# The value projection of a linear-attention mixer: 128 columns per head inside the loop, or 512 columns for four heads ahead of it

### Which function is being tuned?

```python
def _hgrn2_mixer(h, w_in, lb, out_gain, w_out):
    q, f_logit, i, g = jnp.split(h @ w_in, 4, axis=-1)
    log_f = jnp.log(lb + (1.0 - lb) * jax.nn.sigmoid(f_logit))
    k = (1.0 - lb) * jax.nn.sigmoid(-f_logit)
    ...
    _, o = lax.scan(_hgrn2_chunk, s0, (qc, kc, vc, gc))   # gated linear attention; vc is i, by heads
    o = _rmsnorm(o, out_gain).reshape(bsz, seq, A_HEADS * A_VAL_DIM)
    o = o * jax.nn.sigmoid(g.astype(jnp.float32))
    return o.astype(h.dtype) @ w_out
```

### What was edited?

The values' part of the weights is taken out of each head's projection. It comes in two segments of four heads each (values0, values1): for each of the 8 blocks of input channels, 4 weight tiles side by side move as 512 columns past 128 stationary tokens, into the four `acc` banks. values0 is computed before the first head's body, values1 inside it between the two rounds of scores of head 0; ScalarE scales and copies both into one buffer of all heads' values, and only then is `acc` cleared for the outputs. `hg_ex` moves into `tmp` to make room. A head in the loop then has 24 projection tiles where it had 32. VectorE's two value multiplications per head and the one-column copy ahead of each masked copy are gone. The loops over heads are written out. Unit sizes change with the tiles. The diff, at its core:

```diff
     def hgrn_proj(h):
         t = [("a_w_in", k, c * D + h * P) for k in range(KD) for c in (1, 0)]
-        return t + [("a_w_in", k, c * D + h * P) for c in (3, 2) for k in range(KD)]
+        return t + [("a_w_in", k, 3 * D + h * P) for k in range(KD)]
+
+    def hgrn_values(half):
+        return [("a_w_in", k, 2 * D + (4 * half + h) * P) for k in range(KD) for h in range(4)]
...
-            mixer(name, A_HEADS, hgrn_proj, lambda h: [("a_w_out", h, n * P) for n in range(KD)],
-                  (3, 11), (3, 14), (1, 8), closing=lambda p, o: p[:28] + o + p[28:])
+            add(name + ".proj0", 1, 2, 12, lambda i: hgrn_proj(0))
+            add(name + ".values0", 1, 2, 16, lambda i: hgrn_values(0))
+            add(name + ".proj1", 1, 1, 16, lambda i: hgrn_proj(1)[:16])
+            add(name + ".values1", 1, 2, 16, lambda i: hgrn_values(1))
+            add(name + ".gate1", 1, 1, 8, lambda i: hgrn_proj(1)[16:])
+            add(name + ".loop", A_HEADS - 3, 3, 11, lambda i: hgrn_proj(i + 2) + [("a_w_out", i, n * P) for n in range(KD)])
+            add(name + ".close", 1, 3, 11, lambda i: hgrn_proj(A_HEADS - 1)[:16] + [("a_w_out", A_HEADS - 3, n * P) for n in range(KD)]
+                + hgrn_proj(A_HEADS - 1)[16:])
+            for n in range(2):
+                add(f"{name}.out{n}", 1, 1, 8, lambda i, h=A_HEADS - 2 + n: [("a_w_out", h, n * P) for n in range(KD)])
...
-        rests_on_dve_too += [("hgrn.proj1", 2)]
+        rests_on_dve_too += [("hgrn.values0", 1)]
...
-                HG_V_VALUES.after(pe, i, "v")
-                nc.tensor.matmul(wk[:, 2, 0:SEQ], hg_v[:, 0:P], hg_st[:, 0:SEQ], start=True, stop=False, skip_group_check=True)
-                HG_P_O.done(nc.tensor.matmul(wk[:, 2, P:SEQ], hg_v[:, P:SEQ], hg_st[:, SEQ:384], start=False, stop=True,
+                pe.wait_ge(S("hgrn_values_read"), 2 + 2 * (i // 4))
+                v0, v1 = (hg_v[:, b * D + i * P:b * D + i * P + P] for b in range(TB))
+                nc.tensor.matmul(wk[:, 2, 0:SEQ], v0, hg_st[:, 0:SEQ], start=True, stop=False, skip_group_check=True)
+                HG_P_O.done(nc.tensor.matmul(wk[:, 2, P:SEQ], v1, hg_st[:, SEQ:384], start=False, stop=True,
                                              skip_group_check=True), "o")
 
             f_q = side_by_side(x_tiles(wk[:, 0, 0:SEQ], True), x_tiles(wk[:, 0, SEQ:512], False))
             gate_x = x_tiles(wk[:, 1, 0:SEQ], True)
-            token_x = x_tiles(lambda b: wk[:, 1, SEQ + b * P:SEQ + b * P + P], False, tokens=True)
+            def values_x(half):
+
+                def tile(k):
+
+                    def go(hi, lo):
+                        for b in range(TB):
+                            tok = slice(b * P, b * P + P)
+                            dst = acc[:, 2 * half + b, :]
+                            nc.tensor.matmul(dst, x_hi[:, k, tok], hi, start=(k == 0), stop=False, skip_group_check=True)
+                            nc.tensor.matmul(dst, x_hi[:, k, tok], lo, start=False, stop=False, skip_group_check=True)
+                            last = nc.tensor.matmul(dst, x_lo[:, k, tok], hi, start=False, stop=True, skip_group_check=True)
+                        return last
+                    return go
+                return [tile(k) for k in range(KD)]
 
             def first_body():
 
-                seg = proj_place("hgrn", 1)
                 HG_V_PREP.after(pe, 0, "q")
-                use_tiles(pe, *seg, 0, f_q, "hgrn_f_q_done", 15)
-                HG_V_VALUES.after(pe, 0, "gate")
-                use_tiles(pe, *seg, 16, gate_x)
+                use_tiles(pe, proj1, 0, 0, f_q)
                 HG_V_PREP.after(pe, 0, "scaled")
                 round_(0, 0)
-                use_tiles(pe, *seg, 24, token_x[:4])
+                use_tiles(pe, segs["hgrn.values1"], 0, 0, values_x(1), wide=4)
+                HG_V_GATE.after(pe, 0, "gate")
+                use_tiles(pe, segs["hgrn.gate1"], 0, 0, gate_x)
                 HG_V_PREP.after(pe, 1, "q")
                 across(0)
                 HG_V_GATHER.after(pe, 0, "a3")
                 round_(0, 1)
-                use_tiles(pe, *seg, 28, token_x[4:])
+                pe.wait_ge(S("hgrn_values_read"), 4)
+                pe_clear_acc(pe, "hgrn")
                 o(0)
 
             def body(i, closing=False):
...
-                HG_V_VALUES.after(pe, i, "gate")
-                use_tiles(pe, *seg, 16, gate_x + (token_x[:4] if closing else token_x))
+                if not closing:
+                    HG_V_GATE.after(pe, i, "gate")
+                    use_tiles(pe, *seg, 16, gate_x)
                 HG_V_PREP.after(pe, i + 1, "q")
                 across(i)
                 HG_V_GATHER.after(pe, i, "a3")
                 round_(i, 1)
                 HG_V_OUT.after(pe, i - 1, "lo")
-                use_tiles(pe, *seg, 28 if closing else 32, out_tiles(1))
+                use_tiles(pe, *seg, 16 if closing else 24, out_tiles(1))
...
             opening_tiles(pe, "hgrn", (proj0, 0), f_q, 2)
             use_tiles(pe, proj0, 0, 16, gate_x)
-            use_tiles(pe, proj0, 0, 24, token_x[:3])
+            use_tiles(pe, segs["hgrn.values0"], 0, 0, values_x(0)[:2], wide=4)
             pe_mean(pe, "hgrn")
-            pe_clear_acc(pe, "hgrn")
-            use_tiles(pe, proj0, 0, 27, token_x[3:])
+            use_tiles(pe, segs["hgrn.values0"], 0, 8, values_x(0)[2:], wide=4)
             first_body()
-            with pe.Fori(0, loop.n) as r:
-                body(r + 1)
+            for i in range(1, loop.n + 1):
+                body(i)
             body(loop.n + 1, closing=True)
...
+            def read_values(half):
+
+                unit_done(act, (values0, values1)[half], 0, 1)
+                act.wait_ge(S("rstd_ready"), 2 * norm_index["hgrn"] + 2)
+                for b in range(TB):
+                    c = b * D + half * 512
+                    nc.scalar.activation(hg_v[:, c:c + 512], acc[:, 2 * half + b, :], ACT.Copy,
+                                         scale=rstd_tok[:, 2 * b:2 * b + 1]).then_inc(S("hgrn_values_read"), 1)
             act_norm(act, "hgrn")
             round_next(act, proj0, 0, 0)
             HG_V_0.after(act, 0, "m1")
@@ -1233,20 +1270,23 @@
             sigmoids(0)
             HG_V_0.after(act, 0, "one_minus")
             log_f(0)
-            round_next(act, proj0, 0, 2)
+            round_next(act, values0, 0, 0)
             decays(0)
+            round_next(act, values0, 0, 1)
+            read_values(0)
             round_next(act, proj1, 0, 0)
             sigmoids(1)
             out_sigmoid(0)
             log_f(1)
-            round_next(act, proj1, 0, 1)
+            round_next(act, values1, 0, 0)
             decays(1)
+            read_values(1)
+            round_next(act, values1, 0, 1)
             ln_tables()
             square(0)
-            round_next(act, proj1, 0, 2)
-            with act.Fori(0, loop.n - 1) as r:
-                body(r + 1)
-            body(loop.n)
+            round_next(act, gate1, 0, 0)
+            for i in range(1, loop.n + 1):
...
-            def value_gate(i):
-                for b in range(TB):
-                    last = nc.vector.tensor_scalar(hg_v[:, b * P:b * P + P], wk[:, 1, SEQ + b * P:SEQ + b * P + P],
-                                                   rstd_tok[:, 2 * b:2 * b + 1], None, ALU.mult)
-                HG_V_VALUES.done(last, "v")
-                HG_V_VALUES.done(mul(hg_g, wk[:, 1, 0:SEQ], rstd[:, :]), "gate")
+            def gate(i):
+                HG_V_GATE.done(mul(hg_g, wk[:, 1, 0:SEQ], rstd[:, :]), "gate")
 
             def gather(i, rnd, scores=HG_P_SCORES, steps=HG_V_GATHER, banks=(2, 3)):
 
@@ -1317,7 +1356,6 @@
                         steps.after(v, i, "ab"[rnd] + str(n - 1))
                     elif rnd:
                         steps.after(v, i, "a3")
-                    nc.vector.tensor_copy(small[:, 63:64], small[:, 62:63])
...
-            unit_done(v, proj0, 0, 2)
-            value_gate(0)
+            unit_done(v, proj0, 0, 1)
+            gate(0)
             sums(0)
             differences(0)
-            dve_rest(v, proj1, 0, 2)
             scaled(0)
             first_body()
-            with v.Fori(0, loop.n - 1) as r:
-                body(r + 1)
-            body(loop.n)
+            for i in range(1, loop.n + 1):
```

More of the change, by code:

```diff
@@ L663, in dve_norm @@
                 nc.vector.memset(hg_kt, 0.0)
-                nc.vector.memset(hg_st, 0.0)
-                nc.vector.memset(small[:, 62:63], 0.0).then_inc(S("hgrn_zeroed"), 1)
+                nc.vector.memset(hg_st, 0.0).then_inc(S("hgrn_zeroed"), 1)
             for k in range(x_begun(name), KD):
@@ L999, in x_tiles @@
             return [channel_tile(dst, x_hi[:, k, :], x_lo[:, k, :], start and k == 0) for k in range(KD)]
-        hg_f, hg_r, hg_q, hg_k, hg_lf, hg_b, hg_ex, hg_qt, hg_kt, hg_st, hg_v, hg_g, hg_sg, hg_sq, hg_ln, hg_rms, hg_n = take(
```

(32 more changed lines are left out.)

### What did one profiled run look like?

One profiled execution on the slowest core, in us unless ns is written; L12 is line 12 of the kernel. 1 busy time (PEld: TensorE's weight loads), 2 busy tenths in 40 slices (PEclk: granted clock), 3 DMA queues, 4 the chain that ended last, 5 costly groups with the idle time before them and its releaser, 6 DMA issues.

```text
span 1825.6 us, 36701 instructions
## 1 busy us (share of the span) xinstructions
PE 1757.0 (96%) x14498; PEld 1721.6 (94%) x14498; DVE 1191.0 (65%) x1765; ACT 957.9 (52%) x1100; POOL 351.8 (19%) x280
## 2 busy tenths in 40 slices
PE   7999989989999899999999999989899999989998
PEld 7999989989999899998998999988899999989998
DVE  6655589976565665556456555665487776567776
ACT  5444667775444754444345444465455455655553
POOL 2000500030004600026663000566400011020001
PEclk9999999999999999999999999999999999999999
DMA  6656323335555365543434555434245454345552
GB/s 217 209 184 243 132 96 116 116 116 186 201 187 190 111 224 190 201 144 133 138 138 148 187 188 185 173 120 154 97 162 206 165 192 139 116 162 184 185 205 92
DMA packets 45168, 298.25 MB, mean 163 GB/s; under 512 B 5024, under 2 KB 5408, under 8 KB 15920
## 3 DMA queue, kind: packets, MB, share of 16 engines
q1 hardware_dynamic: 45104, 297.38, 46.0%
HBM read 296.31 MB, written 1.05 MB: 163 GB/s over the span
## 4 chain that ended last, share of the span: by engine, by line
PE 82%; DVE 10%; ACT 4%; issue 3%; DMA 1%; POOL 0%; SPq 0%; DVEq 0%; ACTq 0%
PE wk L379 15%; PE wk L380 15%; PE wk L381 15%; PE acc L379 8%; PE acc L380 8%; PE acc L381 8%; DVE x_lo L457 1%; PE wk L391 1%; PE wk L390 1%; PE wk L389 1%; PE wk L1043 1%; DVE sumsq L690 1%; DVE x L422 1%; ACT w_hi L325 1%; DVE w_lo L351 1%
## 5 line engine op out<-in xcount | busy, mean ns | idle before, releaser
L325 ACT ACTIVATE w_hi<-raw 128x2048 fp32r<-128x2048 f32 (+5 forms) x300 | 533.3, 1787 | 406.6 <-PE wk L381 337.7
L380 PE MATMUL wk<-x_lo,w_hi 128*128 128x256 f32 x2560 | 718.3, 281 | 0.0
L379 PE MATMUL wk<-x_hi,w_hi 128*128 128x256 f32 x2208 | 627.4, 284 | 21.4 <-DVE x_lo L457 16.5
L2618 POOL TENSOR_TENSOR w_lo<-raw,w_hi 128x512 fp32r<-128x512 f32 (+1 forms) x274 | 351.0, 1315 | 1459.0 <-ACT w_hi L325 1458.9
L381 PE MATMUL wk<-x_hi,w_lo 128*128 128x256 f32 x2208 | 620.6, 281 | 0.0
L351 DVE TENSOR_TENSOR w_lo<-raw,w_hi 128x2048 fp32r<-128x2048 f32 (+2 forms) x218 | 484.1, 2222 | 169.0 <-ACT w_hi L325 168.8
L380 PEld LDWEIGHTS wk<-x_lo,w_hi 128*128 128x128 f32 x2560 | 484.3, 189 | 0.3
L379 PEld LDWEIGHTS wk<-x_hi,w_hi 128*128 128x128 f32 x2208 | 422.9, 192 | 27.6 <-DVE x_lo L457 18.8
L381 PEld LDWEIGHTS wk<-x_hi,w_lo 128*128 128x128 f32 x2208 | 419.5, 190 | 0.0
L379 PE MATMUL acc<-h_hi,w_hi 128*128 128x256 f32 x1376 | 391.3, 284 | 16.3 <-DVE h_lo L2207 4.7
L380 PE MATMUL acc<-h_lo,w_hi 128*128 128x256 f32 x1376 | 387.7, 282 | 0.0
(11 more groups left out here) (325 smaller groups left out, 2140.5 us busy)
## 6 DMA issues: line engine op xcount, KB each, us to landing
raw<-w_ffn_loop SPq DMA_DIRECT2D x120, 1024.0 KB, 4.8
raw<-w_conv_loop SPq DMA_DIRECT2D x60, 1024.0 KB, 4.8
raw<-w_mla_loop SPq DMA_DIRECT2D x18, 768.0 KB, 4.2
raw<-w_hgrn_loop SPq DMA_DIRECT2D x10, 896.0 KB, 4.5
raw<-w_ple_gate SPq DMA_DIRECT2D x8, 1024.0 KB, 4.7
raw<-w_odd_loop SPq DMA_DIRECT2D x10, 768.0 KB, 4.3
raw<-w_even_loop SPq DMA_DIRECT2D x6, 1024.0 KB, 4.8
raw<-w_odd_proj SPq DMA_DIRECT2D x6, 1024.0 KB, 4.8
```

Of the source, the lines that this page charges most:

```text
L325: nc.scalar.activation(w_hi[slot][:, 0:n], raw[slot][:, 0:n], ACT.Copy).then_inc(S("hi_ready"), 1)
L379: nc.tensor.matmul(dst, hi, a_hi, start=start, stop=False, skip_group_check=True)
L380: nc.tensor.matmul(dst, hi, a_lo, start=False, stop=False, skip_group_check=True)
L2618: last = nc.gpsimd.tensor_tensor(w_lo[slot][:, a:b], raw[slot][:, a:b], w_hi[slot][:, a:b].bitcast(F32), ALU.subtract)
```

### How long did it take before?

| | |
|---|---|
| median of 3 runs | 1820.55 us |
| span of the profiled execution | 1825.6 us |
| TensorE (PE) busy | 1757.0 us, 96%, 14498 matmuls |
| VectorE (DVE) busy | 1191.0 us, 65% |
| ScalarE (ACT) busy | 957.9 us, 52% |
| chain that ended last | PE 82%, DVE 10%, ACT 4% |
| hgrn, stretch of 260 to 365 us | PE busy 104.8 of 105 us, DVE 96.4 us |
| values' matmuls (L389 to L391, 128 columns) | 384 in the program |

### What happened to the run time?

Change in run time: +0.84%.

The changed kernel is slower. Over 20 runs each it takes 1840.84 us (median; 1824.74 to 1848.35) and the kernel before 1825.95 us (1816.23 to 1835.12). The ratio is 1.0084, with a 95% interval of 1.0061 to 1.0106: 11 to 19 us more.

A forecast was written before the change was run, and what follows sets the result against it. The prediction had TensorE nearly always busy in hgrn but VectorE keeping the pace in its loop. Opening 9, loop -10 and last head -2 summed to -3 us, giving 1817 us, range 1804 to 1829 us.

The forecast's parts named there:

- TensorE loses about 20 us of work: In hgrn: 384 value matmuls of 128 columns go (42.7 us), 96 of 512 columns come (22 us), removing about 20 us.
- The loop gains 1.6 us a head, 10 us in all, because VectorE keeps the pace there: In hgrn's loop: a head falls to 20.3 us, 1.6 us less, over six heads 10 us less.
- The forecast's terms for the old head (6.6, 2.1 and 12.7 us): One loop head: TensorE's o, f and q 6.6 us, next first round 2.1, VectorE's gather to second gather 12.7.
- The opening costs 9 us: Start of hgrn: TensorE gets 21.3 us of values where heads 0 and 1 had 10.7; taken as 9 us more.
- the late read of the values: Opening, ScalarE: head 0's square comes behind read_values and a rounding, lengthening its 2.94 us wait by 2 to 3 us.
- A wait of 3 us ahead of the first round is filled by the values: Opening, TensorE: the added value matmuls fill a wait of 3 us.
- The last head gives back 2 us: End of hgrn: the last head takes about 2 us less.
- The strongest way to the other side: Loop: TensorE's idling lowers the clock on f and q of every head; the loop gains nothing, kernel 1828 us.

### Why was the prediction wrong?

The main cause is the order of work in the opening, the stretch up to the product of head 0's scores with its values (o of head 0): it makes the engines take turns. TensorE multiplies the second half of the values between the two score rounds of head 0, and from the first round to the second that makes 17 us in which VectorE has 4.8 us of work. Head 1's preparation on VectorE stands behind the second round, ScalarE's decays behind that, and ScalarE's read of the values behind the decays, so that TensorE then waits 8.2 us to clear the accumulator banks (acc) in which the values lay. With the second half of the values put behind the second round, and the weight work of all engines in that order, hgrn, taken from the first matmul of its norm to that of the next layer's, fell from 207.3 to 195.5 us (194.4 before), and the whole kernel's time as a ratio to before from 1.0084 to 1.0005.

The second cause is a collision: GpSimd's subtractions for the rests (the low parts of the split weights) slow VectorE's subtractions for head 0. hgrn was 6.0 us shorter when it was taken away alone, and 2.2 us shorter when it was taken away besides the order; with both gone hgrn took 193.3 us and the ratio was 0.9974. The stretches come from one execution each. Which part of the new order matters most, TensorE's or that of the other engines, is shown for one piece alone: the read put ahead of the decays gave 3.4 us.

1. **TensorE loses about 20 us of work: right.** 512-column matmuls came every 0.23 us, as four clearing matmuls of that width in 1.10 us had let expect, and TensorE's busy time in hgrn fell by 18.4 us.
2. **The loop gains 1.6 us a head, 10 us in all, because VectorE keeps the pace there: the mechanism right, the sum near by luck.** The four middle heads went from 21.9 to 20.5 us, about 1.5 us each. The forecast's terms for the old head (6.6, 2.1 and 12.7 us) add up to 21.4 and not 21.9 us, so by them the gain is 1.1 us. The 9.0 us of six heads are 5.9 us from the middle four, 4.2 us from the first, where the wait of 2.9 us for the square of head 0 is gone, and 1.1 us lost in the last, at a granted clock of 0.84. With half of VectorE's weight rests in the loop left out, a head took 19.1 us at full clock; with the loops of the kernel before written out it still took 22.0 us, so the gain does not come from the straight code.
3. **The opening costs 9 us: the step that failed.** It cost 22.9 us. The forecast counted 10.6 us of extra values on TensorE, took off a wait of 3 us that they would fill, and added 2 to 3 us for the late read of the values, as a longer wait for the square of head 0; these terms make 9.6 to 10.6 us. The 10.6 us fit: with both causes taken away the opening was 10.9 us longer. The late read was put in the wrong place. The clearing of acc, and o of head 0 behind it, stand behind that read, and the read behind a chain through all three engines: TensorE waited 8.2 us there and not at all for the square. It is a fixed order on ScalarE that made this a wait, as its reversal showed: o of head 0 came 8.2 us earlier, but 4.4 us of that came back as a wait for the square.
4. **A wait of 3 us ahead of the first round is filled by the values: wrong, and part of the same step.** It grew to 6.4 us, since the new weight units keep GpSimd at work just when VectorE forms head 0's differences (7.6 instead of 3.2 us). With that unit's rest on VectorE the first round started 4.2 us earlier.
5. **The last head gives back 2 us: too much.** It gave 1.0 us.
6. **The strongest way to the other side, a falling clock in every head, 1828 us: not in every head, but in two.** In three middle heads of the changed kernel TensorE idled about 3.7 us each at a granted clock of 1.00. In the first head after the opening the clock was 0.89 and in the last of the six 0.84, and they took 21.9 and 21.3 us, where 20.5 and 19.8 us were measured at 1.00 and 0.91 with the second half of the values behind the second round. Together they are 2.9 us longer than there. The first score round ran at half pace, 3.63 us, but it took 3.60 us before as well, so that is no part of the loss; the clearing behind the wait of 8.2 us did lose a little, 2.07 us where it took 1.18 us with the wait gone.

With the pieces as measured the sum is 22.9 - 9.0 - 1.0 = 12.9 us; the forecast had 9 - 10 - 2 = -3 us. The measured 14.9 us differ from that by less than their interval.

### What carries over to other kernels?

Ask what the other engines have to do beside work that is brought ahead of a pipelined loop. Here the opening grew by 22.9 us with that work in front of the round that feeds VectorE, and by 10.9 us, about TensorE's own share, with it behind that round and the collision gone. When a buffer is lent to such work, follow its release through every engine's own program order: an instruction that could run at once may stand behind one that waits for the very engine you are freeing. In a loop that two engines pace in turn, subtract work from the segment each one bounds: 5.3 us less of values on TensorE came with about 1.5 us a head here.

### What did the runs show of the hardware?

**The same layer at two speeds.** 160 us in the middle of the same feed-forward layer, before and then changed:

```profile
425.00:585.00 160.00, 160.00 (x1411) 159.81 (x1411) 92.51 (x77) 68.97 (x61) 12.42 (x10) 1.00 0.54 190
```

```profile
425.00:585.00 160.00, 159.62 (x1355) 159.53 (x1355) 94.07 (x79) 67.68 (x60) 0.00 (x0) 1.00 0.54 191
```

TensorE is full in both at a granted clock of 1.00, yet 56 matmuls fewer fit: 160 / 1411 is 0.113 us, 160 / 1355 is 0.118 us. From norm to norm this layer took 190.0 and 196.1 us. Another feed-forward layer went the other way, 196.2 before and 190.2 changed, and in all eight profiled executions of these kernels each of the two layers had a median spacing of 0.113 or of 0.118 us, nothing between. These two layers cancel each other in the profiled pair. What hid the loss of 12.9 us there is the stretch ahead of hgrn, from the first norm of the program to that of hgrn, and the last stretch of the program, behind its last norm: both had 0.118 us before and 0.113 us changed, and fell from 195.6 to 191.1 us and from 185.4 to 179.6 us. That is why the comparison went by stretches of hgrn and by many runs. What sets the pace stays open.

**The clock did not follow the sum of idle time.** With half of the rests left out two heads ran at 1.00 and the next ones at 0.92 with the same instructions, though TensorE idled only 2.5 us in each, less than in the changed kernel, where three middle heads held 1.00. An opening unchanged from the kernel before took 27.7 us up to o of head 0 in one execution and 32.0 us in another, the longest of its ten, with both rounds at half pace instead of the first alone. A forecast of a kernel with such waits can't count on either.
